# Two passes over the last half of the first gate projection, and one correction step fewer in the roots

### What does this kernel compute?

```python
h = rmsnorm(x, g_pre)                       # x (1, 2048, 1024) float32
(q_a, k_a, v_a, lr_a, z_a, q_b, k_b, v_b, z_b, m_a, m_b) = split_cols(h @ w_in)
log_a = log_sigmoid(lr_a @ w_decay_up + b_decay_up) / 16
o_a = gla_mixer(q_a, k_a, v_a, log_a)       # 4 heads, chunks of 64, state carried forward
y_a = (rmsnorm(o_a, g_gla) * silu(z_a)) @ w_branch_gla
qb, kb = rope(q_b, positions), rope(k_b, positions)   # 16 query heads, 2 key heads of 64
o_b = swa_sink_mixer(qb, kb, v_b, attn_sinks)         # window of 2 chunks
y_b = (o_b * silu(z_b)) @ w_branch_swa
y = sigmoid(m_a + b_a) * y_a + sigmoid(m_b + b_b) * y_b
x = x + rmsnorm(y @ w_out, g_post)
```

### Which lines change?

Five things are edited. The second half (part 1) of the projection ("zB", 0) is computed in two passes: all products with `w_hi` for both tiles, then the two query transposes, then all products with `w_lo`. Its two weight halves are handed over by slices (NPIECED 5 to 7), and the low parts of the second are made before ("QT", 0), after the query rotations, those of the next projection's first half before ("zB", 0). The copy and sum of the halo's keys and values stand ahead of VectorE's wait for the angle factors. ScalarE scales the values of the two own tiles (VectorE did), ahead of its split of the two halves. The roots on GpSimd take one correction step in place of two.

```diff
-INSIDE_AFTER = {("yB", 0): 1, ("out", 0): 1, ("zB", 0): NT + 1, ("qA", 0): NT + 1}
+INSIDE_AFTER = {("yB", 0): 1, ("out", 0): 1, ("qA", 0): NT + 1}
-NPIECED = 5
+NPIECED = 7
-        (("zB", 0), (None, None), (("qB", 0), None)),
-        (("zB", 1), (("KT",), IN_ZB), (("KT",), ("PT", 0))),
+        (("zB", 0), (None, None), (("qB", 0), ("QT", 0))),
+        (("zB", 1), (("KT",), IN_ZB), (("zB", 0), ("PT", 0))),
+HI_BEFORE[chunk_halves(("zB", 0))[0]] = IN_QB
+HI_BEFORE[chunk_halves(("zB", 0))[1]] = IN_QB
...
+            def second_half(job, toks):
+                n = chunk_halves(job)[1]
+                r, banks = SLOT[n], BANKS[job]
+                for t in range(NT):
+                    for k in range(KH):
+                        if t == 0:
+                            pe.wait_ge(first_hi_ok, pieces_before(n) + k + 1)
+                        for part in toks[t]:
+                            mm(bank[banks[t]][:, :], part[:, KH + k, :], w_hi[r][:, k, :], False, False)
+                for held in INSIDE[job]:
+                    run(held)
+                for t in range(NT):
+                    for k in range(KH):
+                        if t == 0:
+                            pe.wait_ge(first_lo_ok, pieces_before(n) + k + 1)
+                        ins = mm(bank[banks[t]][:, :], toks[t][0][:, KH + k, :], w_lo[r][:, k, :],
+                                 False, k == KH - 1)
+                    ins.then_inc(full[banks[t]], 1)
...
                 elif job == ("qB", 1):
-                    for b in BANKS["kv",]:
-                        wait_taken(act, ("kv",), b)
+                    act.wait_ge(rs_ok, 1)
+                    act.wait_ge(halo_sum_ok, 2)
+                    for t, (b, c) in enumerate(((P0, 2 * P), (P1, 0))):
+                        wait_full(act, ("kv",), b)
+                        A(kvn[:, 1 + t, P:2 * P], bank[b][:, c + P:c + 2 * P], ACT.Copy, scale=rs[:, 1 + t:2 + t]) \
+                            .then_inc(own_v_ok, 1)
+                    for n in [n for n in HI_BEFORE if HI_BEFORE[n] == IN_QB]:
+                        split_half(n)
...
                 if kind == "kv":
+                    wait_full(dve, job, P0)
+                    halo_kv = turn[1][CH:P, 0:2 * P]
+                    V.tensor_copy(halo_kv, bank[P0][0:CH, 0:2 * P]).then_inc(halo_sum_ok, 1)
+                    dve.wait_ge(halo_sum_ok, 1)
+                    TT(halo_kv, halo_kv, bank[P0][CH:P, 0:2 * P], ALU.add).then_inc(halo_sum_ok, 1)
                     for n in [n for n in LO_BEFORE if LO_BEFORE[n] == IN_KV]:
                         split_half(n)
                     dve.wait_ge(trig_ok, 1)
+                    dve.wait_ge(halo_sum_ok, 2)
+                    TS(kvn[CH:P, 0, P:2 * P], halo_kv[:, P:2 * P], rs[CH:P, 0:1], None, ALU.mult) \
+                        .then_inc(halo_sum_ok, 1)
                     for t, (b, c) in enumerate(((P0, 0), (P0, 2 * P), (P1, 0))):
...
-                        ins = TS(kvn[toks, t, P:2 * P], kv[:, P:2 * P], rs[toks, t:t + 1], None, ALU.mult)
...
                 link(TT(dst, mean, power, ALU.pow))
-                for k in range(2):
-                    link(TT(t, dst, dst, ALU.mult))
-                    link(TT(t, t, mean, ALU.mult))
-                    link(TS(t, t, -0.5, 1.5, ALU.mult, ALU.add))
-                    ins = TT(dst, dst, t, ALU.mult)
-                    if k == 0:
-                        link(ins)
-                return ins
+                link(TT(t, dst, dst, ALU.mult))
+                link(TT(t, t, mean, ALU.mult))
+                link(TS(t, t, -0.5, 1.5, ALU.mult, ALU.add))
+                return TT(dst, dst, t, ALU.mult)
```

More of the change, by code:

```diff
@@ L33 @@
 NEG = -1e30
-NEWTON = 3
 ROPE_THETA = 10000.0
@@ L125 @@
 plan("out", 1, banks=(M0, M1, K0))
-INSIDE = {("zB", 0): [("QT", 0), ("QT", 1)], ("zB", 1): [("PT", 0)],
+INSIDE = {("zB", 0): [("QT", 0), ("QT", 1)],
+          ("zB", 1): [("PT", 0)],
           ("mB", 0): [("PV", 1), ("SC", 3), ("PT", 2)], ("mB", 1): [("PV", 3)],
@@ L133 @@
           ("yA", 1): [("YT", 0)], ("out", 0): [("YT", 1)]}
+LOW_WEIGHTS_LAST = ("zB", 0)
 HELD = [job for jobs in INSIDE.values() for job in jobs]
@@ L199 @@
 LO_BEFORE = dict(HI_BEFORE)
-START, IN_KV, IN_ZB = "start", "in kv", "in zB"
+START, IN_KV, IN_QB, IN_ZB = "start", "in kv", "in qB", "in zB"
 for _job, _hi, _lo in (
@@ L467, in build @@
         warm_ok, warm_read = sem("warm_ok"), sem("warm_read")
-        third_sum_ok, trig_ok, orh_ok = sem("third_sum_ok"), sem("trig_ok"), sem("orh_ok")
+        third_sum_ok, own_v_ok, orh_ok = sem("third_sum_ok"), sem("own_v_ok"), sem("orh_ok")
+        trig_ok = sem("trig_ok")
         osq_ok, y_ok, esq_ok, first_mean_ok, rms_ok, norm_ok, end_ok = (
@@ L704, in project_chunk @@
                 for step, (half, t) in enumerate(order):
+                    if job == LOW_WEIGHTS_LAST and half:
+                        break
                     n = chunk_halves(job)[half]
@@ L727, in project_chunk @@
                         ins.then_inc(w_used, 1)
+                if job == LOW_WEIGHTS_LAST:
+                    second_half(job, toks)
                 if job == PLAN[-1][0]:
                     last_tile(job, toks[NT - 1])
+            def second_half(job, toks):
[16 more added lines that the diff above has]
+                    ins.then_inc(full[banks[t]], 1)
             def last_tile(job, toks):
@@ L1106, in _ @@
                 elif job == ("qB", 1):
-                    for b in BANKS["kv",]:
-                        wait_taken(act, ("kv",), b)
+                    act.wait_ge(rs_ok, 1)
[6 more added lines that the diff above has]
+                        split_half(n)
+                    act.wait_ge(halo_sum_ok, 3)
+                    act.wait_ge(own_v_ok, NT)
                     for k, (n, t, toks) in enumerate(WINDOWS):
@@ L1406, in _ @@
                     dve.wait_ge(trig_ok, 1)
+                    dve.wait_ge(halo_sum_ok, 2)
+                    TS(kvn[CH:P, 0, P:2 * P], halo_kv[:, P:2 * P], rs[CH:P, 0:1], None, ALU.mult) \
+                        .then_inc(halo_sum_ok, 1)
                     for t, (b, c) in enumerate(((P0, 0), (P0, 2 * P), (P1, 0))):
                         wait_full(dve, job, b)
[L1409 to L1416, removed]
-                        ins = TS(kvn[toks, t, P:2 * P], kv[:, P:2 * P], rs[toks, t:t + 1], None, ALU.mult)
+                        toks, kv = (slice(0, P), bank[b][:, c:c + 2 * P]) if t else (slice(CH, P), halo_kv)
+                        if t:
+                            dve.wait_ge(own_v_ok, t)
+                        ins = rotate(kv[:, 0:P], t, 2, turn[0][toks, t * P:(t + 1) * P], kvn[toks, t, 0:P], toks)
                         if t:
```

### Where does the old version spend its time?

The page is one execution under the profiler, slowest core; times in us unless marked ns, Lnnn a source line. Parts: engine busy times, 40 slices in busy tenths (PEclk is TensorE's granted clock), DMA queues, the critical chain, the costliest instruction groups (busy, mean ns, idle before and its releaser), DMA issues.

```text
span 483.1 us, 6942 instructions; the slowest of 8 cores (480.6 to 483.1 us)
## 1 busy us (share of the span) xinstructions
PE 466.9 (97%) x2603; PEld 382.9 (79%) x2603; DVE 321.7 (67%) x535; ACT 261.4 (54%) x489; POOL 45.6 (9%) x112
## 2 busy tenths in 40 slices
PE   7995999999999999999999999999999999989995
PEld 3984788888887888887788888888888887778885
DVE  3657978887567767897898873462643449486643
ACT  4686269975656456656655533542654436445451
POOL 5823000000200002100400000000000001400020
PEclk9998899999999999999999999999999999999999
DMA  7999255266941552342222136431054244339602
GB/s 185 304 334 284 86 179 179 88 215 197 312 149 45 166 204 109 123 176 96 65 66 75 57 105 220 159 105 65 8 210 155 107 175 155 107 98 320 218 18 87
DMA packets 17105, 72.58 MB, mean 150 GB/s; under 512 B 2160, under 2 KB 2416, under 8 KB 11952
## 3 DMA queue, kind: packets, MB, share of 16 engines
q1 hardware_dynamic: 17072, 72.13, 45.0%
HBM read 71.08 MB, written 1.05 MB: 149 GB/s over the span
## 4 chain that ended last, share of the span: by engine, by line
PE 66%; DVE 13%; ACT 7%; DMA 4%; issue 4%; POOL 3%; SPq 1%; DVEq 0%; ACTq 0%; POOLq 0%
PE bank L685 64%; DMA x_stat<-in_xn 4%; PE bank L793 2%; ACT junk L1058 2%; DVE la L1545 1%; DVE la L1552 1%; DVE w_lo L1296 1%; SPq L580 1%; DVE kd_f L1358 1%; ACT w_hi L1048 1%; ACT w_hi L1034 1%; DVE pre_t_lo L1373 1%; DVE total L1344 1%; DVE row_lo L1378 1%; DVE turn L1333 1%
## 5 line engine op out<-in xcount | busy, mean ns | idle before, releaser
L1296 DVE SCALAR_TENSOR_TENSOR w_lo<-w_raw,col_s,w_hi 128x512 fp32r<-128x512 f32 (+1 forms) x128 | 85.9, 735 | 39.5 <-ACT w_hi L1034 39.3
L685 PE MATMUL bank<-w_hi,own_hi 128*128 128x512 f32 (+1 forms) x240 | 94.1, 392 | 1.5 <-DVE w_lo L1296 1.5
L1034 ACT ACTIVATE w_hi<-w_raw,col_s 128x512 fp32r<-128x512 f32 (+1 forms) x128 | 80.1, 704 | 26.1 <-DMA w_raw<-in_w 26.1
L685 PE MATMUL bank<-w_lo,own_hi 128*128 128x512 f32 (+1 forms) x240 | 92.5, 385 | 0.0
L685 PE MATMUL bank<-w_hi,own_lo 128*128 128x512 f32 (+1 forms) x240 | 90.5, 386 | 0.0
L685 PEld LDWEIGHTS bank<-w_hi,own_hi 128*128 128x128 f32 x240 | 45.7, 190 | 11.8 <-DVE w_lo L1296 2.2
L685 PEld LDWEIGHTS bank<-w_lo,own_hi 128*128 128x128 f32 x240 | 45.5, 190 | 9.1
L685 PEld LDWEIGHTS bank<-w_hi,own_lo 128*128 128x128 f32 x240 | 45.5, 190 | 8.2
L685 PE MATMUL bank<-w_hi,pre_t_hi 128*128 128x512 f32 x112 | 44.6, 398 | 0.0
L685 PE MATMUL bank<-w_lo,pre_t_hi 128*128 128x512 f32 x112 | 43.8, 391 | 0.0
L685 PE MATMUL bank<-kd_hi,row_hi 128*128 128x512 f32 x112 | 43.7, 390 | 0.0
(11 more groups left out here) (221 smaller groups left out, 845.9 us busy)
## 6 DMA issues: line engine op xcount, KB each, us to landing
w_raw<-in_w SPq DMA_DIRECT2D x40, 1024.0 KB, 6.7
pre_stat<-in_xn SPq DMA_DIRECT2D x14, 512.0 KB, 8.4
pre_t_raw<-in_xt SPq DMA_DIRECT2D x14, 512.0 KB, 4.3
row_raw<-in_xn SPq DMA_DIRECT2D x28, 256.0 KB, 2.9
w_raw<-in_w SPq DMA_DIRECT2D x2, 512.0 KB, 7.4
own_raw<-in_xt SPq DMA_DIRECT2D x2, 512.0 KB, 9.9
x_stat<-in_xn SPq DMA_DIRECT2D x2, 512.0 KB, 22.1
x_end<-in_xn SPq DMA_DIRECT2D x2, 512.0 KB, 8.3
```

Of the source, the lines that this page charges most:

```text
L685: return nc.tensor.matmul(dst, weights, moving, start=start, stop=stop)
L1034: ins = A(piece(w_hi, n, k), piece(w_raw, n, k), ACT.Copy, scale=g)
L1296: ins = STT(piece(w_lo, n, k), piece(w_raw, n, k), g, as_f32(piece(w_hi, n, k)), ALU.mult, ALU.subtract)
```

### What were the times without the change?

| | |
|---|---|
| time, median of 3 runs | 484.7 us (484.62 to 485.03) |
| the profiled execution's own time, its span | 484.86 us, 483.1 us on the slowest core (480.6 to 483.1) |
| PE, PEld busy | 466.9 us (97%), 382.9 us |
| DVE, ACT, POOL busy | 321.7, 261.4, 45.6 us |
| chain that ended last | PE 66%, DVE 13%, ACT 7%, DMA 4%, issue 4%, POOL 3% |
| 41 to 48 us of the span | PE busy 1.91 us, DVE busy 6.75 us, granted clock 0.80 |
| 48 to 54 us of the span | PE busy 5.82 us, DVE busy 5.93 us, granted clock 0.66 |

### Did it help?

Change in run time: -1.3%.

The changed kernel takes 478.43 us (median of 4 runs, 477.94 to 478.99) against 484.66 us (484.39 to 485.03): a ratio of 0.9871, 95% interval 0.9854 to 0.9888, 6.2 us faster. The profiled spans of its cores are 474.8 to 477.1 us where they were 480.6 to 483.1. Ratios compare only executions in which no core shows a long stretch of lowered clock.

What follows compares the result with a forecast made beforehand. Where the change acts, VectorE and GpSimd ahead of TensorE were taken as the limit. Early gain after give-back 4.2 us, late root 1.3 us: 484.7 - 4.2 - 1.3 = 479.2 us, range 477.4 to 481.2.

Steps and rivals of the forecast that it cites:

- The first term: GpSimd's early root, ahead of the keys: one correction step fewer brings the angle factors 1.1 us sooner.
- The second term: VectorE before the keys: halo copy and sum move into idle time, two value products to ScalarE; 1.4 us.
- The third term: VectorE's query rotations: 2.73 us of low pieces move behind them, so the query transposes start 5.2 us sooner.
- The fourth term: Behind the query transposes: short TensorE waits before second gate projection and first probabilities give some back, leaving 4.2 us.
- The fifth term: Late in the kernel: TensorE's 1.6 us wait for the normalised branch output shrinks through shorter roots; 1.3 us.
- The strongest case for the other side: Between 73 and 91 us full VectorE and ScalarE absorb the gain, displaced weight loads add waits; about 486 us, slower 0.03.

### Why was the prediction right, and where it missed?

**The main cause.** TensorE's query transposes, and through them all that follows, waited for a row of work on VectorE, and the change shortens that row at two ends. It starts 2.5 us sooner, since the halo's sum and the values are off it and GpSimd's angle factors come earlier, and four low weight pieces of 2.73 us together move from ahead of the last two query rotations to behind them. The transposes start at 53.69 us of the span in place of 58.80. With the new front and roots but the projection in one pass, the kernel took 480.40 us; with the passes complete and only VectorE's four pieces put back ahead of the rotations, the distance from VectorE's first key sum (below: from the keys) to the first transposes of probabilities was 27.68 us on the cores whose clock stayed at 1.00, against 25.32 in the changed kernel and 27.63 in the kernel before. The two passes in themselves bring nothing: they let TensorE go on without the pieces, so that the pieces can be late. Together (2.5 and 2.3 us) with 1.4 us from the roots of branch A this is the whole 6.2 us. The hand-over by slices was never run apart from the passes, nor the halo's sum apart from ScalarE's values.

**The first term, one correction step fewer in the early root (1.1 us forecast), was right.** From GpSimd's first root operation to the last angle factor the kernel before took 7.98 us and the changed one 6.95: 1.03 us. The reason for not counting the full 2.2 us of the step held too. In the changed kernel the factors run while VectorE makes low parts, and each takes twice as long until that ends:

```profile
35.20 0.74 POOL L1754 TENSOR_SCALAR cos_r<-cos_t,rs 128x32 f32<-128x32 f32 x1
...
37.24 0.79 POOL L1754 TENSOR_SCALAR cos_r<-cos_t,rs 128x32 f32<-128x32 f32 x1
...
38.60 0.36 POOL L1754 TENSOR_SCALAR cos_r<-cos_t,rs 128x32 f32<-128x32 f32 x1
```

The same operation takes 0.74 and 0.79 us while VectorE's splits run (34.93 to 37.80) and 0.36 behind them. The Trainium skill, page "GPSIMD Engine Reference", section 1 (Specifications), says that GpSimd's SBUF interfaces are shared with VectorE, with contention when a VectorE instruction has two SBUF inputs; a split reads `w_raw` and `w_hi`, so this trace agrees.

**The second term, halo sum and values off VectorE's path (1.4 us), was right.** From the end of the last angle factor to the first key sum the kernel before took 3.37 us, the changed one 1.93: 1.44 us.

**The third term, four low pieces (2.73 us) moved behind the query rotations and so the transposes 5.2 us sooner in all, was right:** 5.11 us.

**The fourth term was mis-sized.** The forecast let 1.0 us of the transposes' 5.2 be given back by new waits, leaving 4.2; only 0.34 us were, leaving 4.8 at the first transposes of probabilities. The waits are there, 0.59 us for the bank of the gate projection and 0.25 us for the probabilities. What the sum lacked is a gain: behind the transposes TensorE had 12 matmuls of the projection to do before the scores and now has 8, so the scores start 4.00 us after the transposes in place of 4.65. Then 0.67 us are lost before the second gate projection and 0.32 before the probabilities' transposes: -0.65 + 0.67 + 0.32 = 0.34.

**The fifth term, the late root (1.3 us), was right.** TensorE's wait for branch A's output fell from 1.6 to 0.3 us, and the transposes there gained 1.37 us more than was there at 110 us. With two correction steps put back in every root the kernel took 480.66 us, and the wait was 1.7 us again. The forecast names two roots, 2.2 us shorter together, and doesn't say why 1.3 us of it count. In the changed kernel the first of them is off the chain, which runs through TensorE's matmuls to 410.86 us; from the start of ScalarE's squares for the second root (417.27 us before, 412.21 after) to the transposes 1.12 us are gained, which is the second root, and another 0.25 us ahead of those squares.

**What the prediction left out is TensorE's clock.** The kernel before had a granted clock of 0.80 and 0.66 in the stages from 41 to 54 us, the changed one 1.00 in both. Its matmuls there:

```profile
48.78 0.63 PE L685 MATMUL bank<-w_hi,own_lo 128*128 128x512 f32 x1
49.21 0.63 PE L685 MATMUL bank<-w_lo,own_hi 128*128 128x512 f32 x1
```

0.43 us from matmul to matmul, against 0.23 in the changed kernel, is the lower of the two levels, 1.2 GHz, against 2.4. It looks like the cause and isn't: with the idle time of the kernel before filled by unused matmuls the clock was 1.00, and the time 483.95 us, ratio 0.9992 (0.9982 to 1.0001). But the terms aren't independent of it. In the kernel before with the two passes as its only change (482.35 us), the four cores whose clock stayed at 1.00 had the probabilities' transposes 2.3 us nearer to the keys, and the slowest core, with TensorE idle 3.2 us for the keys and a clock of 0.90 and 0.83 behind it, only 1.7 us nearer. With that idle time filled all eight had the 2.3 us (481.66 us). The earlier keys cut the wait to 1.2 us on the slowest core, and all eight cores of the changed kernel kept a clock of 1.00; that is worth 0.6 us on the cores that end last. The plain sum of the terms counts that silently to the passes.

**The strongest case for the other side did not come.** VectorE and ScalarE were said to be so full between 73 and 91 us that they might absorb the gain. The early gain is 4.77 us at 67 us of the span and 4.81 at 110: the work of both engines moved with TensorE's.

The prediction of 479.2 us is 0.8 us above the measured 478.43. The interval of the ratio, 5.4 to 7.1 us of gain, would leave room for that much; that 0.6 us of it is the fourth term is told by the distances inside the executions.

### What carries over to other kernels?

When an engine waits, look for the row of back-to-back work behind the wait, and ask of each piece in it whether the next thing waited for needs it; a consumer can often be split so that the piece is needed later (here all products with high parts first). Size what is given back by the whole stretch up to the next common point, with the work that moved ahead of it too, not by the new waits alone. A lowered clock beside a slow stretch is not its cause as long as another engine comes last there; filling the idle time with unused matmuls tells it in one run. Read such distances on every core: cores of one execution differ in their clock, and an extra loss that only some of them show beside a lower clock comes from the clock.

### What did the runs show of the hardware that was not expected?

The same idle time lowers the clock on one core and not on another. With the four low pieces put back ahead of the last two query rotations, TensorE stood idle 2.8 to 3.2 us before the query transposes on every core; from 54 to 61 us the granted clock was 1.00 on cores 0 and 1, 0.83 on core 3 and 0.76 on the other five. In the changed kernel the wait of 1.2 us before the key transposes left the clock at 1.00. With the projection in one pass core 3 had the same 1.2 us and 1.9 us of waiting for low parts, and a clock of 0.79 from 41 to 48 us; cores 5 and 6 waited 2.8 us for low parts, in two pieces, and kept 1.00. The Trainium skill, page "TensorE: Matmul & The Clock Gate", section "What's actually happening", says of the slow matmuls at a kernel's start that their number is run-variable; here such a spread shows in the middle of a kernel, and between the cores of one execution.

On cores 2, 3, 6 and 7 of the execution with the four pieces put back there was a second effect. Core 2, in stages as above:

```profile
56.00:58.00 2.00, 2.00 (x12) 2.00 (x11) 0.69 (x1) 1.00 (x2) 0.00 (x0) 0.50 0.00 0
...
60.00:62.00 2.00, 2.00 (x45) 1.64 (x45) 2.00 (x4) 2.00 (x4) 0.00 (x0) 1.00 0.00 0
...
66.00:68.00 2.00, 2.00 (x9) 1.69 (x8) 1.93 (x6) 1.42 (x9) 0.00 (x0) 0.81 0.98 373
...
210.00:220.00 10.00, 10.00 (x51) 8.38 (x50) 7.91 (x14) 6.82 (x12) 0.00 (x0) 0.81 0.27 97
...
230.00:240.00 10.00, 10.00 (x57) 8.27 (x56) 7.37 (x14) 7.06 (x13) 0.00 (x0) 1.00 0.37 132
```

The clock drops to 0.50 behind the idle time, recovers, falls to 0.81 a few microseconds later, and stays there for some 160 us of steady matmuls before it returns to 1.00. These cores took 495.7 to 497.9 us, the others 477.9 to 479.4. The same page of the Trainium skill, "TensorE: Matmul & The Clock Gate", section "Seeing it yourself", tells of a limiter at 13/16 of the clock (0.81) that takes a whole die and holds while the load lasts; the level agrees, the rest does not always, and the measurement decides: here only two cores of each die had it, and it ended with TensorE as busy as before. In one execution of the kernel before, of 542.4 us, it was all four cores of a die (mean clock 0.81 to 0.82), in another, of 501.5 us, two of them. Whether the idle time brings it on is open. All 4 executions with the pieces put back had it on some cores, 2 of 6 with the idle time filled as well, and 2 of 7 of the kernel before that ran beside those; but 0 of 6 of the kernel before that ran beside the first 4, and 1 of 13 beside the other runs.
